# LayerNorm sums in a decoder layer: chunks added on GpSimd ahead of 7 sum matmuls, in place of 20 sum matmuls

### What does this kernel compute?

```python
def _layer_norm(x, g, b):
    xf = x.astype(jnp.float32)
    mu = jnp.mean(xf, axis=-1, keepdims=True)
    var = jnp.mean(jnp.square(xf - mu), axis=-1, keepdims=True)
    y = (xf - mu) * lax.rsqrt(var + LN_EPS) * g.astype(jnp.float32) + b.astype(jnp.float32)
    return y.astype(x.dtype)
...
def _layer(x, pos, ...):
    ...
    mix = jnp.einsum('bte,ed->btd', jnp.concatenate([att, pool], axis=-1), w_out)
    x1 = _layer_norm(ALPHA * x + mix, ln1_g, ln1_b)
    ff, new_conv = _conv_ffn(x1, conv_buf, w_up, b_up, w_conv, b_conv, w_down)
    x2 = _layer_norm(ALPHA * x1 + ff, ln2_g, ln2_b)
```

### What does the change do?

For the rough mean, GpSimd adds chunks 0 to 3 elementwise into `x_acc`, and one matmul sums it. For the two moments it adds chunks 0 to 5, less the shift, into `x_acc` and their squares into `sq_acc`; TensorE takes one matmul for each of these, behind chunk 7, and then one for each moment of chunks 6 and 7. That makes 1 + 2 + 4 = 7 sum matmuls for each norm in place of 4 + 16 = 20, and 3 + 10 = 13 additions on GpSimd. The squares' ring of 4 now waits for GpSimd's additions in place of TensorE's sums.

```diff
--- before.py
+++ after.py
@@ -1404,6 +1404,7 @@
     T = EC
     ORDER = list(range(AC, DC)) + list(range(AC))
     HEAD = DC // 2
+    ADDED = 6
     D_AT = {12: 0, 20: 1, 28: 2}
 
     with ExitStack() as ctx:
@@ -1436,11 +1437,12 @@
         h, cv, gp = m.sb("h", [P, HR, HALO + T]), m.sb("cv", [P, HR, T]), m.sb("gp", [P, 2, T])
         last_p, last_s = m.sb("last_p", [P, FC, 2, HALO]), m.sb("last_s", [P, FC, 2, HALO])
         sq = m.sb("sq", [P, 4, T])
+        x_acc, sq_acc = m.sb("x_acc", [P, T]), m.sb("sq_acc", [P, T])
         shift, mean, var, root, inv, t1 = (m.sb(n, [P, T]) for n in ("shift", "mean", "var", "root", "inv", "t1"))
         ps = m.ps("all", [P, 8, 512])
 
         names = ("x_in coef_in share_set wo_hi_done wo_lo_done att_hi att_lo pool_mixed pool_hi pool_lo y_done "
-                 "summed shift_done shift_in less_done sq_done moments mean_sq mean_ready var_ready root_ready centred scaled "
+                 "summed raw_chain raw_added x_added sq_added shift_done shift_in less_done sq_done moments mean_sq mean_ready var_ready root_ready centred scaled "
                  "x_hi_done x_fine x_lo_done y_ready y_end_ready u_hi_done u_lo_done up_done up_out halo_put "
                  "tap0 tapped gelu_done gated g_hi_done g_lo_done tails wd_hi_done wd_lo_done piece_done chain chain2").split()
         s = {n: m.sem(n) for n in names}
@@ -1500,25 +1502,34 @@
 
         @block.tensor
         def _(pe):
-            def first_sum(L, n):
-
-                pe.wait_ge(s["summed"], DC * L + n + 1)
-                last = nc.tensor.matmul(ps[:, SUMS[L][0], 0:T], share[:, :], xr[:, n, :], start=n == 0, stop=n == HEAD - 1)
-                if n == HEAD - 1:
-                    last.then_inc(s["shift_done"], 1)
+            def first_sum(L):
+
+                pe.wait_ge(s["raw_added"], L + 1)
+                nc.tensor.matmul(ps[:, SUMS[L][0], 0:T], share[:, :], x_acc[:, :], start=True, stop=True).then_inc(s["shift_done"], 1)
+
+            def gathered_sums(L):
+
+                pe.wait_ge(s["x_added"], (ADDED - 1) * (L + 1))
+                nc.tensor.matmul(ps[:, SUMS[L][1], 0:T], share[:, :], x_acc[:, :], start=True, stop=False)
+                pe.wait_ge(s["sq_added"], (ADDED - 1) * (L + 1))
+                nc.tensor.matmul(ps[:, SUMS[L][2], 0:T], share[:, :], sq_acc[:, :], start=True, stop=False)
 
             def sums(L, n):
                 pe.wait_ge(s["less_done"], DC * L + n + 1)
-                nc.tensor.matmul(ps[:, SUMS[L][1], 0:T], share[:, :], xr[:, n, :], start=n == 0, stop=n == DC - 1)
+                nc.tensor.matmul(ps[:, SUMS[L][1], 0:T], share[:, :], xr[:, n, :], start=False, stop=n == DC - 1)
                 pe.wait_ge(s["sq_done"], DC * L + n + 1)
-                nc.tensor.matmul(ps[:, SUMS[L][2], 0:T], share[:, :], sq[:, n % 4, :], start=n == 0, stop=n == DC - 1).then_inc(s["moments"], 1)
+                last = nc.tensor.matmul(ps[:, SUMS[L][2], 0:T], share[:, :], sq[:, n % 4, :], start=False, stop=n == DC - 1)
+                if n == DC - 1:
+                    last.then_inc(s["moments"], 1)
 
             def after(L, n):
 
-                if 1 <= n <= HEAD:
-                    first_sum(L, n - 1)
-                for c in {5: (0, 1), 6: (2, 3, 4, 5), 7: (6, 7)}.get(n, ()):
-                    sums(L, c)
+                if n == HEAD:
+                    first_sum(L)
+                if n == DC - 1:
+                    gathered_sums(L)
+                    for c in range(ADDED, DC):
+                        sums(L, c)
 
 
             pe.wait_ge(keep["wp_in"], 32)
@@ -1578,7 +1589,7 @@
             def square(L, n):
                 act.wait_ge(s["less_done"], DC * L + n + 1)
                 if n >= 4:
-                    act.wait_ge(s["moments"], DC * L + n - 3)
+                    act.wait_ge(s["sq_added"], (ADDED - 1) * L + max(n - 4, 1))
                 nc.scalar.activation(sq[:, n % 4, :], xr[:, n, :], ACT.Square).then_inc(s["sq_done"], 1)
 
             def load_root():
@@ -1587,7 +1598,7 @@
                 nc.scalar.activation(warm[:, :], share[:, 0:1], ACT.Sqrt)
 
             def take_root(L):
-                act.wait_ge(s["moments"], DC * (L + 1))
+                act.wait_ge(s["moments"], L + 1)
                 nc.scalar.activation(t1[:, :], ps[:, SUMS[L][1], 0:T], ACT.Square).then_inc(s["mean_sq"], 1)
                 act.wait_ge(s["var_ready"], L + 1)
                 nc.scalar.activation(root[:, :], var[:, :], ACT.Sqrt).then_inc(s["root_ready"], 1)
@@ -1711,7 +1722,7 @@
 
             def scale_rows(L):
 
-                dve.wait_ge(s["moments"], DC * (L + 1))
+                dve.wait_ge(s["moments"], L + 1)
                 dve.wait_ge(s["mean_sq"], L + 1)
                 nc.vector.scalar_tensor_tensor(var[:, :], ps[:, SUMS[L][2], 0:T], EPS, t1[:, :], ALU.add, ALU.subtract).then_inc(s["var_ready"], 1)
                 nc.vector.tensor_copy(mean[:, :], ps[:, SUMS[L][1], 0:T]).then_inc(s["mean_ready"], 1)
@@ -1815,6 +1826,29 @@
 
         @block.gpsimd
         def _(pool):
+            def add_raw(L):
+
+                for c in range(1, HEAD):
+                    pool.wait_ge(s["summed"], DC * L + c + 1)
+                    if c > 1:
+                        pool.wait_ge(s["raw_chain"], (HEAD - 2) * L + c - 1)
+                    step = nc.gpsimd.tensor_tensor(x_acc[:, :], xr[:, 0, :] if c == 1 else x_acc[:, :], xr[:, c, :], ALU.add)
+                    step.then_inc(s["raw_chain" if c < HEAD - 1 else "raw_added"], 1)
+
+            def add_rest(L):
+
+                for c in range(1, ADDED):
+                    done = (ADDED - 1) * L + c - 1
+                    pool.wait_ge(s["less_done"], DC * L + c + 1)
+                    if c > 1:
+                        pool.wait_ge(s["x_added"], done)
+                    nc.gpsimd.tensor_tensor(x_acc[:, :], xr[:, 0, :] if c == 1 else x_acc[:, :], xr[:, c, :], ALU.add).then_inc(s["x_added"], 1)
+                    pool.wait_ge(s["sq_done"], DC * L + c + 1)
+                    if c > 1:
+                        pool.wait_ge(s["sq_added"], done)
+                    nc.gpsimd.tensor_tensor(sq_acc[:, :], sq[:, 0, :] if c == 1 else sq_acc[:, :], sq[:, c % 4, :], ALU.add)\
+                        .then_inc(s["sq_added"], 1)
+
             def centre(L):
                 pool.wait_ge(s["mean_ready"], L + 1)
                 for c in range(DC):
@@ -1837,6 +1871,8 @@
                 nc.gpsimd.tensor_tensor(g_lo[:, f, :], gp[:, f % 2, :], g_hi[:, f, :].bitcast(F32), ALU.subtract).then_inc(s["g_lo_done"], 1)
 
             nc.gpsimd.memset(share[:, :], 1.0 / D).then_inc(s["share_set"], 1)
+            add_raw(0)
+            add_rest(0)
             centre(0)
             for c in range(DC):
                 pool.wait_ge(s["x_fine"], c + 1)
@@ -1847,6 +1883,8 @@
                     put_halo(n)
                 if n % 2 == 1 and 0 <= n // 2 - 2 < FC:
                     g_rest(n // 2 - 2)
+            add_raw(1)
+            add_rest(1)
             centre(1)
 
 
```

### Where does the old version spend its time?

The page is one execution under the profiler, slowest core; times in us unless marked ns, Lnnn a source line. Parts: engine busy times, 40 slices in busy tenths (PEclk is TensorE's granted clock), DMA queues, the critical chain, the costliest instruction groups (busy, mean ns, idle before and its releaser), DMA issues. The chain is left out here.

```text
span 806.7 us, 14217 instructions; the slowest of 8 cores (784.1 to 806.7 us)
## 1 busy us (share of the span) xinstructions
PE 715.3 (89%) x5393; PEld 686.1 (85%) x5393; DVE 490.3 (61%) x863; ACT 382.4 (47%) x727; POOL 251.3 (31%) x372
## 2 busy tenths in 40 slices
PE   4768999999999887994889999979599999999992
PEld 3668999999998786884779989969499999999992
DVE  4345566575658555572636666566758999856405
ACT  4243534343434434432045556744367787755402
POOL 0124111111101232310046666710526767540003
PEclk9889999999999998997579999999679999999996
DMA  8963786768565886854989897041346555436301
GB/s 219 276 170 95 214 240 179 226 178 226 181 194 151 220 237 201 249 169 132 246 170 279 226 233 250 29 166 56 133 120 186 169 184 177 134 109 252 113 1 54
DMA packets 75143, 142.07 MB, mean 176 GB/s; under 512 B 8956, under 2 KB 50460, under 8 KB 75076
## 3 DMA queue, kind: packets, MB, share of 16 engines
q1 hardware_dynamic: 65780, 107.35, 44.9%
q0 software_dynamic: 9296, 33.82, 14.7%
HBM read 117.18 MB, written 23.96 MB: 175 GB/s over the span
## 5 line engine op out<-in xcount | busy, mean ns | idle before, releaser
L127 PE MATMUL C_ps_all<-C_x_hi,C_u_hi 128*128 128x266 f32 x352 | 104.0, 295 | 10.0 <-POOL C_x_lo L1843 9.6
L129 PE MATMUL C_ps_all<-C_x_hi,C_u_lo 128*128 128x266 f32 x352 | 102.7, 292 | 0.0
L128 PE MATMUL C_ps_all<-C_x_lo,C_u_hi 128*128 128x266 f32 x352 | 102.5, 291 | 0.0
L1175 PE MATMUL B_ps_l<-B_qa,B_ka 128*128 128x258 f32 (+2 forms) x256 | 78.2, 325 | 18.8 <-DMA B_kb<-sc_k 10.5
L1383 POOL TENSOR_TENSOR B_p_lo<-B_p,B_p_hi 128x516 fp32r<-128x516 f32 x45 | 58.2, 1295 | 91.2 <-ACT B_p_hi L1259 91.2
L127 PE MATMUL A_ps_b<-A_w_hi,A_x_hi 128*128 128x264 f32 (+1 forms) x272 | 79.3, 291 | 0.0
L127 PEld LDWEIGHTS C_ps_all<-C_x_hi,C_u_hi 128*128 128x128 f32 x352 | 68.4, 194 | 12.6 <-issue 9.3
L128 PE MATMUL A_ps_b<-A_w_lo,A_x_hi 128*128 128x264 f32 (+1 forms) x272 | 77.8, 286 | 0.0
L129 PE MATMUL A_ps_b<-A_w_hi,A_x_lo 128*128 128x264 f32 (+1 forms) x272 | 77.6, 285 | 0.0
L127 PE MATMUL A_ps_a<-A_x_hi,A_w_hi 128*128 128x256 f32 (+1 forms) x256 | 74.0, 289 | 0.2 <-DVE A_kst L751 0.2
L1176 PE MATMUL B_ps_l<-B_qb,B_kb 68*128 68x258 f32 (+5 forms) x256 | 73.4, 307 | 0.0
(11 more groups left out here) (270 smaller groups left out, 2246.6 us busy)
## 6 DMA issues: line engine op xcount, KB each, us to landing
C_u_raw<-w_up_t SPq DMA_DIRECT2D x44, 512.0 KB, 3.9
sc_v<-A_vst SPq DMA_DIRECT2D x16, 768.0 KB, 5.6
C_wd_raw<-w_down_t SPq DMA_DIRECT2D x16, 704.0 KB, 5.3
sc_k<-A_kst SPq DMA_DIRECT2D x16, 512.0 KB, 3.9
B_ka<-sc_k SPq DMA_DIRECT2D x32, 256.0 KB
A_x_raw<-x_prev SPq DMA_DIRECT2D x7, 1024.0 KB, 10.6
B_va<-sc_v SPq DMA_DIRECT2D x8, 768.0 KB, 7.2
B_vl<-sc_v SPq DMA_DIRECT2D x8, 768.0 KB, 9.4
```

The costliest lines, as they stand in the source:

```text
L127: nc.tensor.matmul(out, a_hi, b_hi, start=first, stop=False)
L128: nc.tensor.matmul(out, a_hi, b_lo, start=False, stop=False)
L129: return nc.tensor.matmul(out, a_lo, b_hi, start=False, stop=last)
L1175: nc.tensor.matmul(out, ka[:, b, keys], qa[:, h, cols], start=True, stop=False, skip_group_check=True)
```

### How long did it take before?

| | |
|---|---|
| time, median of 3 runs | 809.37 us (798.42 to 810.86) |
| the profiled execution, slowest core | 806.7 us (all cores 784.1 to 806.7) |
| TensorE matmul busy | 715.3 us, 89% |
| VectorE busy | 490.3 us, 61% |
| ScalarE busy | 382.4 us, 47% |
| GpSimd busy | 251.3 us, 31% |
| mean granted TensorE clock of the slowest core | 0.940 |

### What was expected?

TensorE was taken to bound both projections, each sum matmul costing 0.45 us. 6.3 us (second norm) plus 3.4 (first) gave 9.7 off 809.4, about 799.5, set to 798.5 for an earlier 798.4 run; range 787 to 804.

### What happened to the run time?

The kernel now needs 1.2% less time.

The changed kernel takes 796.55 us (median of 4 runs, 791.37 to 797.59), the kernel before 805.87 us in the same comparison (4 runs, 798.42 to 810.86). The ratio is 0.988 with a 95% interval of 0.984 to 0.993; the medians are 9.3 us apart.

A forecast was written before the change was run, and what follows sets the result against it.

The forecast's parts named there:

- The second norm: Behind the down-projection: 15 of 20 matmuls leave TensorE's stream, 6.7 us, the last is pushed by 0.45 us; net 6.3 us.
- The first norm: At the output projection: 13 matmuls out, 5.85 us, less TensorE's wait for GpSimd's ten additions; net 3.4 us.
- the two end times: First norm's last sum matmul: ended near 569.9 us before, forecast to end at 566.5 us after.
- The step that missed: First norm: projection ends about 562 us, GpSimd's additions near 564.3, so TensorE waits some 2 us behind the projection.
- the sharing with VectorE: First norm: GpSimd's ten additions, chained and sharing with VectorE, were put at 0.9 us each.
- The matmul term: First norm: 13 sum matmuls leave TensorE's stream and give back 5.85 us.
- The way to end slower: TensorE's new wait ahead of the first norm keeps the up-projection at half clock longer, 15 us, giving 814 us.

### Why was the prediction right in its sum, and where a step of it failed?

It forecast 798.5 us, range 787 to 804, and within 2%; measured were 796.55 us and a ratio of 0.988. The size of the gain was forecast as 9.7 us. Between marks that both kernels have, from the start of the last stage to the end, the trace shows 10.2 (median of 8 cores): 3.9 in the first norm, behind the output projection, and 6.3 in the second, behind the down-projection. The stretch of the first norm runs from GpSimd's memset of `share` to ScalarE's square of the mean, that of the second from GpSimd's last piece of the up-projection (`g_lo`) to the same square.

**The main cause.** TensorE sets the pace of both projections, and the 15 float32 sum matmuls that leave its stream in each norm, 0.45 us each, gave back their own time, less what waits took in the first norm. With GpSimd's additions kept and the 15 matmuls put back, the ratio to the kernel before was 1.0002 (0.9963 to 1.0041), against 0.988 without them; the second norm's stretch went from 64.3 back to 71.0 us, 6.7 us for 15 matmuls of 0.45.

**The second norm: right, term by term.** The forecast was 6.7 us out of the stream and 0.45 us back, because six matmuls in a row follow the last chunk where before there were four with a gap: 6.3 us net. Measured were 6.75 us less up to the last residual and 0.45 us more behind it, and with the change in this norm alone the stretch was 64.3 us against 70.6. GpSimd had finished its additions at 764.6 us, 13 us ahead of the matmul that reads them.

**The first norm: the net near, its terms not.** The forecast took 13 matmuls out, 5.85 us, and had TensorE wait some 2 us behind the projection for GpSimd's ten additions, at 0.9 us each. That would be 3.85 us; its net of 3.4 came from the two end times, 569.9 and 566.5 us, so it charged 2.45 us in all for what happens behind the projection. Measured were 3.9 net (38.3 to 34.4 us).

The step that missed is the wait, in place. Behind the projection 0.8 us were lost: the additions took 0.85 us each, and from the last residual to the square of the mean it was 3.47 us, against 2.69 in the second norm, where nothing waits. The other 1.6 us were lost inside the projection, where the forecast had none. The largest part, 1.1 us, is the last weight chunk (4.07 us from TensorE's start on the seventh chunk to its start on the eighth, 2.96 where nothing waits; median of 8 cores). GpSimd's additions slow VectorE's operations on two SBUF inputs: five subtractions of the shift from 1.81 to 2.75 us, and the low part of the weight chunk from 1.23 to 1.81. Before, that chunk was ready 5.0 us ahead of TensorE; the shortened stream used up this slack, and the slow operations are late for it. With the 15 matmuls put back beside all additions, these operations were as slow (2.74 and 1.79 us), and the chunk was ready 4.0 to 4.4 us ahead of TensorE on the 8 cores. With eight of the ten additions left out, the wait behind the projection was gone (2.69 us), the weight operation took 1.23 us and the stretch 32.9 us in place of 34.4. The forecast named the sharing with VectorE as a cost to GpSimd, and not as one to VectorE and through it to TensorE.

The matmul term was off too: with 15 matmuls out and 0.45 us back at the end, as in the other norm, it is 6.3 us and not 5.85. That the loss came out at its forecast size, 2.4 us beside 2.45, is luck, since two thirds of it were lost at a place that the forecast did not name.

Of the 2.4 us, 1.4 are shown by leaving additions out. A further 0.5 is worked out from rows and isolated by no run: with the subtractions slow, ScalarE's cast of the last weight chunk began 2.30 us after the first of them, and 1.83 before the change; the same 2.30 us stood with eight additions left out, as the two that remain fall beside the subtractions. The cause of the last 0.5 us stays open; part of it is the matmul for the rough mean, which waited 0.2 to 0.5 us on three cores.

**The way to end slower did not come.** It was that a longer idle stretch of TensorE would keep the granted clock low into the up-projection. From the first norm's square of the mean to the last `g_lo` of the up-projection the cores took 151.1 us before and 151.0 us after.

**The level.** 809.4 us stood before the change, from three runs; the forecast allowed for the scatter by going 1 us under its sum. With a fourth run the kernel before stands at 805.9 us, so of the distance from 809.4 to 796.55 some 3.5 us are scatter between runs and 9.3 us the change.

### What carries over to other kernels?

Where an engine is busy all the time and in order, the work taken out of its stream is worth its full time as long as what replaces it is ready when the stream gets there: with 21.9 us from the first subtraction of the shift to the last residual (second norm) all of the 6.75 us left the stream, with 8.5 us (first norm) 2.4 us were lost again. The shortened stream also comes earlier to everything else that feeds it: look up how much slack each feeder had, here 5.0 us for the last weight chunk, before work is taken out ahead of it. When work goes to GpSimd, cost it twice: its own duration, and the slower VectorE operations with two SBUF inputs that run beside it; look for those that the bounding engine waits for. In a kernel whose runs scatter by 1%, measure a 1% change by stretches between marks that both kernels have, on all cores.

### What did the runs show of the hardware?

- GpSimd's float32 addition of 128x266 took 0.66 or 0.76 us with no VectorE operation beside it (760.27 and 759.56, core 2), 0.78 to 0.96 beside VectorE's short operations on two SBUF inputs, and 1.57 to 1.75 where it started behind a 128x1024 one. VectorE's same-sized subtraction takes 0.43 us, so alone GpSimd is 1.5 to 1.8 times as slow. The Trainium skill, GPSIMD Engine Reference, section Key points, calls VectorE about twice as fast for elementwise work; at this size the rows show less.
- In the rows of core 2, the operation that started first kept its time and the other one paid. An addition that began at 543.24 took 0.66 us, and the 128x1024 operation of VectorE that began at 543.50 took 1.49 us in place of 1.23. An addition that began at 546.54, 0.09 us behind such an operation, took 1.75 us; VectorE's took its 1.23.
- VectorE's operations with one PSUM input, like the residual at 556.18, took their 0.42 us also while GpSimd was adding.
- In one execution of the kernel before, the last stage starts on the 8 cores between 509.6 and 531.8 us, and from there to the end they need 273.4 to 275.0 us. So the difference between the cores, 784.1 to 806.7 us, comes from the stages ahead; the last one agrees within 0.6%. That the scatter between runs comes from there too is likely and not shown.
